# Two small outputs of a hybrid decoder layer: pool rows turned from SBUF, and the normaliser n stored as rows in one transfer

## What was changed

It has two parts. In the first, u with tokens in partitions is no longer a second product. ACT copies the sample columns of u once more, in order, to a tile `ust`; PE turns `ust` and the last 15 prompt columns of `u_` against the fp32 identity, two turns for each of the two blocks. PE therefore waits until ACT has freed the units b = 4 and b = 3 of both blocks. For groups 1 to 3 the unit moves behind the first `za` unit of the following list. In the second, POOL copies column 256 of the state into a tile `nP` at each head's end, PE turns all four heads' columns once in step 69, ACT copies the 8 rows of 128, and SP stores them in one transfer in step 70.

```diff
 def units_u(g):
-    return [...] + [("u", 2 * g + ib, b) for ib in range(2) for b in BL] + [("utok", g)]
+    return [...] + [("u", 2 * g + ib, b) for ib in range(2) for b in BL]
...
-    seq += units_front(z1, units_mix(0)) + units_fm("k", 1)
+    seq += [z1[0], ("utok", 1)] + units_front(z1, units_mix(0))[1:] + units_fm("k", 1)
...
         def pe_utok(pe, g):
-            wt = wslot[W_SLOT[("u", g)]]
-            w_ready(pe, "u", g)
             bank = pe_claim(pe, ("utok", g))
-            for k in range(8):
-                pe.matmul(out=ps[:, bank, 0:256], lhsT=xnT[:, k, CS:CS + 128], rhs=wt[:, k, :], start=(k == 0), stop=(k == 7))
-            for k in range(8):
-                ins = pe.matmul(out=ps[0:15, bank, 256:512], lhsT=xnT[:, k, TP - 15:TP], rhs=wt[:, k, :], start=(k == 0), stop=(k == 7))
+            for ib in range(2):
+                u = u_[ib]
+                pe.wait_ge(*is_free(("u", 2 * g + ib, 4)))
+                pe.wait_ge(*is_free(("u", 2 * g + ib, 3)))
+                pe.transpose(out=ps[:, bank, 128 * ib:128 * ib + 128], in_=ust[ib], identity=identf)
+                ins = pe.transpose(out=ps[0:15, bank, 256 + 128 * ib:384 + 128 * ib], in_=u[:, UP0 + 16 + TP - 15:UP0 + 16 + TP], identity=identf)
...
+                if cb >= 2:
+                    act.wait_ge(*due("pe_utok", cb // 2 - 1))
+                act.activation(out=ust[cb % 2], in_=ps[:, bank, 16:144], func=AF.Copy)
...
+        def pool_nP(pool, h):
+            pool.wait_ge(*is_free(("U", h, 16)))
+            pool.tensor_copy(out=nP[:, 2 * h:2 * h + 2], in_=C_st[h % 2][:, :, 256]).then_inc(*tick("pool_nP", h))
+        def pe_nP(pe):
+            pe_claim(pe, ("nP",))
+            pe.wait_ge(*due("pool_nP", 3))
+            pe.transpose(out=ps[0:8, 7, 0:128], in_=nP[:, :], identity=identf).then_inc(*tick("pe_nP"))
+        def act_nP(act):
+            act.wait_ge(*due("pe_nP"))
+            act.wait_ge(*due("smallout", "ns"))
+            act.activation(out=sn_tok[0:8, 0:128], in_=ps[0:8, 7, 0:128], func=AF.Copy).then_inc(*freed(("nP",)))
...
-                        sp.dma_start(out=n_prompt[h1].rearrange("(dc p o) -> p dc o", p=128, o=1), in_=C[:, :, 256:257], **NCD
-                                     ).then_inc(*land(f"Cout{h1 % 2}", h1))
...
+                if s == 70:
+                    sp.wait_ge(*is_free(("nP",)))
+                    sp.dma_start(out=n_prompt.rearrange("h (d p) -> (h d) p", p=128), in_=sn_tok[0:8, 0:128]).then_inc(*land("smallout", "np"))
```

More of the change, by code:

```diff
@@ L133, in units_u @@
 def units_u(g):
-    return [("sprev", 2 * g), ("sprev", 2 * g + 1)] + [("u", 2 * g + ib, b) for ib in range(2) for b in BL] + [("utok", g)]
+    return [("sprev", 2 * g), ("sprev", 2 * g + 1)] + [("u", 2 * g + ib, b) for ib in range(2) for b in BL]
 def units_za(g):
@@ L164, in units_pool @@
     seq = units_za(0) + units_u(1)
-    seq += units_front(z1, units_mix(0)) + units_fm("k", 1)
-    seq += units_u(2) + units_front(z2, units_mix(1)) + g0[0:6]
-    seq += units_u(3) + units_front(z3, units_mix(2)) + g0[6:10] + g1[0:2]
+    seq += [z1[0], ("utok", 1)] + units_front(z1, units_mix(0))[1:] + units_fm("k", 1)
+    seq += units_u(2) + [z2[0], ("utok", 2)] + units_front(z2, units_mix(1))[1:] + g0[0:6]
+    seq += units_u(3) + [z3[0], ("utok", 3)] + units_front(z3, units_mix(2))[1:] + g0[6:10] + g1[0:2]
     m = units_mix(3)
@@ L319, in bank_table @@
                 seq.append((("ph", h3, SC), 2))
+        if s == 69:
+            seq.append((("nP",), 7))
     for j in (15, 16):
@@ L408, in build_pass @@
         nnT = sb("nnT", [128, 2, 64])
+        nP = sb("nP", [128, 8])
         sn_tok = sb("sn_tok", [64, 256])
@@ L482, in build_pass @@
         pooled = cv.get([128, 2, TY], BF16)
+        ust = [cv.get([128, 128]) for _ in range(2)]
         ps_stage = cv.get([128, D])
@@ L1188, in dve_U @@
                     dve.wait_ge(*due(f"Cout{h % 2}", h - 2))
+                    dve.wait_ge(*due("pool_nP", h - 2))
                 dve.tensor_copy(out=C[:], in_=ps[:, 4:6, 0:257]).then_inc(*freed(("U", h, ct)))
@@ L1427, in tensor_program @@
                         pe_H5(pe, h3, SC)
+                if s == 69:
+                    pe_nP(pe)
             for j in (15, 16):
@@ L1483, in scalar_program @@
                     act_out(act, s - 56)
+                if s == 69:
+                    act_nP(act)
             for j in range(15, 17):
@@ L1631, in gpsimd_program @@
                             pool_rstd(pool, h1, SC)
+                            pool_nP(pool, h1)
                 if s >= 56:
@@ L1675, in sync_program @@
                         sp.wait_ge(*is_free(("U", h1, 16)))
-                        sp.dma_start(out=C_prompt[h1].rearrange("(dc p) e -> p dc e", p=128), in_=C[:, :, 0:256]).then_inc(*land(f"Cout{h1 % 2}", "C", h1))
-                        sp.dma_start(out=n_prompt[h1].rearrange("(dc p o) -> p dc o", p=128, o=1), in_=C[:, :, 256:257], **NCD
-                                     ).then_inc(*land(f"Cout{h1 % 2}", h1))
+                        sp.dma_start(out=C_prompt[h1].rearrange("(dc p) e -> p dc e", p=128), in_=C[:, :, 0:256]).then_inc(*land(f"Cout{h1 % 2}", h1))
                 if h == 3 and t == 5:
@@ L1696, in sync_program @@
             sp.wait_ge(*due("psout", 15))
-            sp.wait_ge(*due("smallout", "ns"))
+            sp.wait_ge(*due("smallout", "np"))
         block.tensor(tensor_program)
```

## What the kernel has to compute

```python
proj = rms_norm(h, norm_w) @ w_in
u_a, z_a, q, k, v, o, z_b, i_pre, f_pre = jnp.split(proj, cuts, axis=-1)
pooled, pool_rows = causal_multiscale_pool(u_a, pool_prev, pos0)   # pool_rows: last 15 rows of u
y_a = mixed * pool_scale * silu(z_a)                               # mixed: pooled @ w_pool per group
...
C_new = decay[..., None, None] * C + jnp.einsum('bhs,bhsd,bhse->bhde', w_end, k, v)
n_new = decay[..., None] * n + jnp.einsum('bhs,bhsd->bhd', w_end, k)
...
return h + concatenate([y_a, y_b]) @ w_out, pool_rows, (C, n, m)
```

## The kernel as it stood

| | us |
|---|---|
| median of 3 runs | 756.01 (748.45, 756.01, 758.92) |
| the profiled execution | 759.8 |
| span of its slowest core (core 2) | 758.3 |
| spans of its eight cores, lowest and highest | 727.2 and 758.3 |

### One profiled run, no edit

One profiled execution on the slowest core, in us unless ns is written; L12 is line 12 of the kernel. 1 busy time (PEld: TensorE's weight loads), 2 busy tenths in 40 slices (PEclk: granted clock), 3 DMA queues, 4 the chain that ended last, 5 costly groups with the idle time before them and its releaser, 6 DMA issues.

```text
span 758.3 us, 15876 instructions; the slowest of 8 cores (727.2 to 758.3 us)
## 1 busy us (share of the span) xinstructions
PE 685.5 (90%) x4454; PEld 396.1 (52%) x4528; DVE 408.4 (54%) x933; ACT 326.4 (43%) x685; POOL 179.0 (24%) x401
## 2 busy tenths in 40 slices
PE   1899999999999899989779999897999779999994
PEld 1654454455544566655446665565666435555541
DVE  2862626355474365655535656564654337676742
ACT  2752433323332455564345665464654234343311
POOL 2530000000000223333313423332324212332210
PEclk9999999999999999999979999999999799999997
DMA  8996115051110234436944435864336965666494
GB/s 200 276 239 105 19 29 98 1 85 29 30 45 13 43 110 112 113 103 78 87 111 112 113 101 87 121 128 112 100 97 46 145 196 189 195 202 208 148 77 173
DMA packets 51892, 84.85 MB, mean 112 GB/s; under 512 B 5190, under 2 KB 40130, under 8 KB 51794
## 3 DMA queue, kind: packets, MB, share of 16 engines
q1 hardware_dynamic: 46338, 64.41, 31.2%
q0 software_dynamic: 5472, 19.42, 19.4%
HBM read 75.83 MB, written 27.85 MB: 137 GB/s over the span
## 4 chain that ended last, share of the span: by engine, by line
PE 73%; DMA 16%; issue 4%; DVE 3%; ACT 2%; SPq 1%; POOL 0%; DVEq 0%; ACTq 0%; POOLq 0%
PE ps L748 41%; PE ps L1325 13%; PE ps L1048 6%; DMA reg_a<-sC 5%; DMA yT<-xp 4%; DMA wslot<-wo 3%; DMA xnT<-xp 2%; DMA C_sample<-reg_a 2%; PE ps L768 2%; PE ps L1170 2%; PE ps L1179 2%; PE ps L1217 1%; PE ps L1222 1%; PE ps L1052 1%; PE ps L1286 1%
## 5 line engine op out<-in xcount | busy, mean ns | idle before, releaser
L748 PE MATMUL ps<-xnT,wslot 128*128 128x512 bf16 (+2 forms) x1864 | 376.3, 350 | 10.3 <-ACT reg_t L886 4.3
L748 PEld LDWEIGHTS ps<-xnT,wslot 128*128 128x128 bf16 x1920 | 171.3, 99 | 168.4 <-issue 13.6
L1325 PE MATMUL ps<-wslot,yT 128*128 128x512 bf16 x529 | 124.7, 388 | 7.3 <-DMA wslot<-wo 3.9
L1262 POOL TENSOR_TENSOR stt<-stt,mhalf 128x1 f32<-128x1 f32 x68 | 39.0, 574 | 310.3 <-DVE stt L1255 310.3
L1325 PEld LDWEIGHTS ps<-wslot,yT 128*128 128x128 bf16 x544 | 53.5, 100 | 68.3 <-issue 13.4
L1296 DVE SCALAR_TENSOR_TENSOR yT<-ps,mh,yT 128x128 bf16<-128x128 bf16 x136 | 41.5, 345 | 80.0 <-PE ps L1286 80.0
L1048 PE MATMUL ps<-wslot,xnT 128*128 128x256 bf16 (+1 forms) x464 | 60.9, 275 | 12.0 <-ACT reg_t L888 11.4
L1100 DVE SCALAR_TENSOR_TENSOR reg_a<-ps,EX,cst 128x128 bf16<-128x128 f32 x68 | 23.8, 350 | 68.3 <-PE ps L1082 64.9
L1048 PEld LDWEIGHTS ps<-wslot,xnT 128*128 128x128 bf16 (+1 forms) x464 | 44.7, 98 | 29.5 <-issue 13.8
L1136 POOL TENSOR_SCALAR reg_g<-reg_a,Wf 128x256 bf16<-128x256 bf16 x64 | 59.5, 930 | 0.0
L1209 ACT ACTIVATE reg_b<-reg_a 128x512 bf16<-128x512 f32 x64 | 40.1, 626 | 30.2 <-DMA reg_a<-sC 30.2
(11 more groups left out here) (162 smaller groups left out, 838.4 us busy)
## 6 DMA issues: line engine op xcount, KB each, us to landing
reg_a<-sC SPq DMA_DIRECT2D x64, 256.0 KB, 3.2
C_sample<-reg_a SPq DMA_DIRECT2D x64, 256.0 KB, 2.7
wslot<-wi POOLq DMA_DIRECT2D x28, 512.0 KB, 9.8
yT<-xp SPq DMA_DIRECT2D x16, 512.0 KB, 12.2
xnT<-xp SPq DMA_DIRECT2D x16, 512.0 KB, 5.4
y_prompt<-xnT SPq DMA_DIRECT2D x16, 512.0 KB, 5.8
wslot<-wo POOLq DMA_DIRECT2D x8, 512.0 KB, 21.8
C_prompt<-reg_a SPq DMA_DIRECT2D x4, 256.0 KB, 11.8
```

Of the source, the lines that this page charges most:

```text
L748: ins = pe.matmul(out=ps[:, bank, 0:n], lhsT=wt[:, k, f0:f0 + 128], rhs=xnT[:, k, c0:c0 + n], start=(k == 0), stop=(k == 7))
L1262: pool.tensor_tensor(out=s[:, 11:12], in0=s[:, 10:11], in1=mhalf[:, :], op=ALU.pow).then_inc(*tick("pool_pow", i))
L1325: ins = pe.matmul(out=ps[:, bank, :], lhsT=yT[:, ic, c0:c0 + 128], rhs=wt[:, o0:o0 + 512], start=(ic == 0), stop=(ic == 15))
```

## Timing with the edit

Run time went down by 4.3%.

| | before | after |
|---|---|---|
| median us (runs) | 756.07 (4) | 722.94 (4) |
| profiled execution, us | 759.8 | 723.9 |
| spans of the eight cores, us | 727.2 to 758.3 | 716.6 to 722.4 |

The ratio is 0.957, with a 95% interval of 0.948 to 0.966. One of the four runs after took 833.5 us with one die at a lower clock; the ratio leaves it out, and the median of the other three is 722.0 us.

A forecast was written before the change was run, and what follows sets the result against it. The slowest core was taken as the bound, held by DMA stalls after n_prompt, with PE bounding the pool stage. 759.8 - 31 (n store) - 3.6 (utok) + 0.3 (cost) = 725.5, rounded to 725 us; range 713 to 745.

The forecast's parts named there:

- The bound: Slowest core sets the time: core 2 runs core 0's program 30.0 us apart, losing time to stalls core 0 mostly lacks.
- The n store, 31 us: Heads' ends: removing four n_prompt stores of 256 single elements gains 31 us, between 28.7 and 32.6.
- core 0's own stall at the output weights: PE behind the last output weights on core 0: 2.9 us idling plus 1.0 at half clock, 3.9 us, partly regained.
- Why small pieces occupy the engines: n_prompt's 4-byte pieces: below 512 B the engine reads, modifies and writes; the 17.4 us landing leans to that side.
- The new way of n: Step 69 and the end: POOL's copy hidden, the end not waiting for the n store; cost taken as 0.3 us.
- utok: Pool stage: fp32 turns replace products, gaining 1.20 us in each of three groups, 3.6 us; group 0 costed at nothing.
- The sum: Whole kernel, from the profiled execution: 759.8 - 31 - 3.6 + 0.3 = 725.5 us, rounded to 725; chance 0.72.
- Bandwidth at the third place: Rival at the output weights: transfer size limits, that stall stays, the gain shrinks to about 23 us, 733.5; chance 0.13.
- C_prompt: Rival at the heads' ends: C_prompt's store occupies the engines; 756.5 us, or 741 if blame is shared; chance 0.12.
- PE's wait for ACT: Slower rival, pool stage: PE waits for ACT's u copy, 0.2 us expected, bound 0.70; 761.7 us; chance 0.03.

The follow-up runs named there:

- `utok` alone: The kernel before with only the first part of the change, its four n_prompt stores kept: median 755.0 us, beside 759.0 of the kernel before.

## Afterwards

### Why the prediction was right, and where terms were off

*The bound.* Right. Core 2 lost to the stalls what core 0 did not, and the eight cores came within 6 us.

*The n store, 31 us.* The mechanism was right, the size somewhat low. Core 2's stretches give 33.5 us, above the 32.6 that I had as the upper bound. The part taken from the difference between the cores, 28.7 us, nearly held: from the first C_prompt to the end core 2 now takes 372.3 us and core 0 370.4, so all but 1.8 of the difference is gone. The term mis-sized is core 0's own stall at the output weights. I priced it at 3.9 us, of which part would go, some 2.3 in the sum; the third stretch of core 0 shrank by 6.4. In the windows over that stretch PE's idle time fell by 4.3 us (139.59 - 133.04 before, 133.17 - 130.93 after) and its busy time by 2.1. I had counted 2.9 of the idle time and 1.0 of the slower work. Windows of core 0 from the third head's end on show the rest, two before and the first of them now:

```profile
555.03:580.00 24.97, 21.34 (x185) 16.18 (x184) 10.58 (x35) 12.64 (x30) 10.09 (x20) 1.00 1.02 127
580.00:590.00 10.00, 7.08 (x28) 2.77 (x27) 2.44 (x4) 2.75 (x6) 1.86 (x4) 0.83 0.94 236
...
551.87:576.84 24.97, 22.73 (x191) 16.91 (x190) 12.04 (x36) 13.58 (x33) 11.35 (x25) 1.00 0.92 188
```

Ahead of the stall PE stood 3.6 us, where it now stands 2.2; and 10 us at a mean granted clock of 0.83 are more than the 1.0 us that I took for the slower work.

*Why small pieces occupy the engines.* Here the prediction leaned on one sentence of the Trainium skill, that below 512 B the engine reads, modifies and writes ("DMA: Bandwidth & Descriptors", "Specifications"). Being under 512 B is not by itself what costs: 4-byte elements 512 bytes apart land in 3.4 us and 64-byte pieces in 3.7. What costs is many single elements close together. Why is open. That writes to one block of memory go one after the other fits the three distances, but no run shows what the memory does, and the 1024 elements in 18 us would need the blocks to work side by side.

*The new way of n.* Right. PE does not wait for POOL, and the last y store lands after 2.6 us, so the end does not wait for the n store. The cost of 0.3 us is too small to be seen apart.

*utok.* Forecast 3.6 us, measured 3.3 on six cores and 1.7 to 1.8 on cores 6 and 7. Four turns in a row do take 0.11 us each, as in group 0. In groups 1 to 3 the new unit was forecast at 0.44 + 0.20 = 0.64 us and takes 0.89 from its first turn to the mix, as the wait for ACT breaks the row: the profile's 0.17 us per group is not its whole price. Against that the removed products took 1.93 us from start to start, not 1.84, and 3 x (1.93 - 0.89) is 3.1. In group 0 nothing was gained, as forecast; the wait for DVE went from 0.34 to 1.77 us. But the sum put the longer wait itself at nothing, and where the clock fell behind it, on two cores, it took back 1.6 us. The extra copies on ACT cost PE nothing but the wait already counted.

*The sum.* That 725 lies so close to the result is in part luck. The sum followed core 2 from 758.3 down by 34.3 us; core 2 went down by 40.2, of which 3.4 lie in the loading, which the sum left as it was. The time after is set by core 7, whose loading took 4.7 us longer than core 2's and whose clock fell in the pool stage.

*The rivals.* Bandwidth at the third place fell: there is no wait for output weights left, and they land in 8.7 us. C_prompt fell by the run without it. PE's wait for ACT is real, but with 0.3 us by the start times it is less than half of the bound of 0.70.

### What to carry to other kernels

When DMA engines are busy and little moves, look for the store that was issued just before, and count its pieces and how close together they land, not its bytes. Such a store costs what is queued behind it: here four of them cost 46 us in the middle of the heads and 33 at their ends, and one of four times the elements at the end of the program 3 us at most. And work saved on an engine just ahead of a wait for another engine is not saved until something is moved into the wait. Where the longer wait was followed by a lower clock of TensorE, it even took back 1.6 of 3.3 us.

### What the runs showed of the hardware

- 256 elements of 4 bytes side by side land after 17.7 us (10.9 to 17.7 by core and run), 16 bytes apart after 5.2 (4.2 to 7.2), 512 bytes apart after 3.4 (3.4 to 3.8); 256 pieces of 64 bytes side by side after 3.7 (3.4 to 3.8). 1024 elements in one store occupied the engines for some 18 us.
- While single elements side by side are written, transfers on the other queue are held up too: the output weights, which POOL issues, land after 21.8 us with the stores and 8.7 without. A share of 0.81 to 1.06 moved 36 to 57 GB/s, where the loading stage moves 263 to 276 at the same share.
- A row of four fp32 turns, two of them of 128 columns and two of 15, follows at 0.11 us each, although one alone has a record of 0.27 to 0.30 us.
- With a wait of 1.8 us ahead of L670 the granted clock fell to its lower level on 2 and 3 of 8 cores in two runs of the changed kernel, and on 5 of 8 with `utok` alone; there the stretch to the first C_prompt took 1.5 to 2.0 us longer. With a wait of 0.34 us, or with none, it fell on none of 32 cores.
